# A state-space group's distance matmuls, each set of four heads one gate unit later

**Profile.** One profiled execution on the slowest core, in us unless ns is written; L12 is line 12 of the kernel. 1 busy time (PEld: TensorE's weight loads), 2 busy tenths in 40 slices (PEclk: granted clock), 3 DMA queues, 4 the chain that ended last, 5 costly groups with the idle time before them and its releaser, 6 DMA issues.

```text
span 1357.0 us, 19563 instructions
## 1 busy us (share of the span) xinstructions
PE 1242.3 (92%) x7954; PEld 720.1 (53%) x7954; DVE 570.7 (42%) x1302; ACT 282.6 (21%) x530; POOL 52.9 (4%) x43
## 2 busy tenths in 40 slices
PE   5988999998989999999799999999998789999995
PEld 2565777764644444444366655556565434444442
DVE  1534663545261223322544565787402612233224
ACT  2333223220131000000133231344100310000001
POOL 0000000000000000000000021332000000000000
PEclk9999999997989999999999999999999899999998
DMA  9503213479649999998642243344713399999970
GB/s 389 246 0 125 82 63 125 147 305 361 266 160 419 418 418 419 420 417 331 261 163 84 84 153 126 118 153 186 279 51 122 149 418 419 418 419 419 420 314 40
DMA packets 53135, 336.14 MB, mean 248 GB/s; under 512 B 5185, under 2 KB 5697, under 8 KB 15537
## 3 DMA queue, kind: packets, MB, share of 16 engines
q1 hardware_dynamic: 51664, 323.45, 59.3%
q0 software_dynamic: 1376, 11.36, 2.2%
HBM read 318.83 MB, written 15.96 MB: 247 GB/s over the span
## 4 chain that ended last, share of the span: by engine, by line
PE 81%; DVE 8%; DMA 3%; issue 3%; ACT 2%; POOL 2%; SPq 1%; DVEq 0%; ACTq 0%; PEldq 0%
PE bank L1308 24%; PE bank L698 22%; PE bank L1275 5%; PE bank L1229 5%; PE bank L1343 5%; PE bank L718 3%; PE bank L778 2%; DMA pool<-w_ada_in 2%; DMA pool<-moe_w_up_in 1%; DVE pool L2338 1%; POOL pool L643 1%; PE bank L1150 1%; PE bank L749 1%; DVE x L2446 1%; PE bank L1167 1%
## 5 line engine op out<-in xcount | busy, mean ns | idle before, releaser
L698 PE MATMUL bank<-h,pool 128*128 128x320 f32 x1280 | 365.8, 443 | 10.6 <-ACT pool L1563 3.3
L1308 PE MATMUL bank<-pool 128*32 128x512 f32 (+1 forms) x2304 | 341.0, 594 | 15.0 <-PE bank L1308 6.5
L698 PEld LDWEIGHTS bank<-h,pool 128*128 128x128 f32 x1280 | 243.4, 193 | 126.1 <-issue 26.7
L1308 PEld LDWEIGHTS bank<-pool 128*32 128x32 f32 (+1 forms) x2304 | 106.8, 118 | 229.3 <-issue 215.1
L1343 PE MATMUL bank<-pool 128*128 128x320 f32 x256 | 76.1, 441 | 9.2 <-PE bank L1308 6.7
L1275 PE MATMUL bank<-pool 128*128 128x128 f32 (+1 forms) x768 | 77.3, 278 | 0.8 <-issue 0.8
L1275 PEld LDWEIGHTS bank<-pool 128*128 128x128 f32 (+1 forms) x768 | 74.0, 190 | 3.0 <-issue 1.0
L2446 DVE SCALAR_TENSOR_TENSOR x<-bank,mod,x 128x256 f32<-128x256 f32 x64 | 30.7, 479 | 103.8 <-PE bank L1343 103.8
L2446 DVE SCALAR_TENSOR_TENSOR x<-bank,pool,x 128x256 f32<-128x256 f32 x64 | 30.7, 479 | 103.7 <-PE bank L1343 103.7
L1343 PEld LDWEIGHTS bank<-pool 128*128 128x128 f32 x256 | 46.2, 189 | 50.7 <-issue 30.9
L1229 PE MATMUL bank<-pool 128*128 128x320 f32 x256 | 69.3, 433 | 0.3 <-PE bank L1229 0.3
(11 more groups left out here) (405 smaller groups left out, 1202.8 us busy)
## 6 DMA issues: line engine op xcount, KB each, us to landing
pool<-moe_w_gate_in SPq DMA_DIRECT2D x64, 1024.0 KB, 16.7
pool<-moe_w_up_in SPq DMA_DIRECT2D x64, 1024.0 KB, 17.8
pool<-moe_w_down_in SPq DMA_DIRECT2D x64, 1024.0 KB, 14.3
pool<-w_ada_in SPq DMA_DIRECT2D x48, 1024.0 KB, 8.6
pool<-ssd_w_in_in SPq DMA_DIRECT2D x20, 1024.0 KB, 7.9
pool<-ab_w_in_in SPq DMA_DIRECT2D x16, 1024.0 KB, 22.5
pool<-ssd_state_in SPq DMA_DIRECT2D x4, 2048.0 KB, 10.3
ssd_s_out<-pool SPq DMA_DIRECT2D x4, 2048.0 KB, 9.3
```

The lines of the kernel that those rows point to most:

```text
L698: mm = pe.matmul(b[:, 0:T], ws[kk // 4][:, kk % 4, mt * P:(mt + 1) * P], rhs[:, kk * T:(kk + 1) * T], start=(kk == 0), stop=(kk == nk - 1))
L1308: mm = pe.matmul(b[at:at + w_, :], lhs(kk0 + kk)[:, at:at + w_], ws[e][:, o_:o_ + BANK], start=(first and kk == 0), stop=(last and kk == p ...
```

**Starting point.**

- median of 3 runs: 1359.41 us (1359.11 to 1364.81)
- profiled execution: 1358.92 us, span 1357.0 us
- TensorE matmul (PE) busy: 1242.3 us, 92%
- VectorE (DVE) busy: 570.7 us, 42%
- ScalarE (ACT) busy: 282.6 us, 21%
- GpSimd (POOL) busy: 52.9 us, 4%
- mean granted TensorE clock: 0.973

**Reference program.**

```python
def _ssd_scan(x, dt, a, bm, cm, s0):
    ...
    def step(s, inp):
        xc, dtc, bc, cc = inp
        cum = jnp.cumsum(dtc * a, axis=1)
        seg = jnp.exp(jnp.where(incl, cum[:, :, None] - cum[:, None, :], -jnp.inf))
        cb = jnp.einsum('btgn,bsgn->btsg', cc, bc)
        y = jnp.einsum('btsgr,bsgrp->btgrp', cb[..., None] * seg * dtc[:, None], xc)
        y = y + jnp.einsum('btgn,bgrpn->btgrp', cc, s) * jnp.exp(cum)[..., None]
        x_end = xc * (jnp.exp(cum[:, -1:] - cum) * dtc)[..., None]
        s = jnp.exp(cum[:, -1])[..., None, None] * s + jnp.einsum('bsgn,bsgrp->bgrpn', bc, x_end)
        return s, y
```

**Patch.** Within a group, the distances of the first four heads move from behind gate unit 0 to behind gate unit 1 (and behind the norm of the group before), those of the other four from behind unit 1 to behind unit 2 (in front of the states). ScalarE's exponentials move with them, since it reads its banks in TensorE's order. VectorE's and GpSimd's programs are unchanged.

```diff
                     u = SXBC + 4 * gi
                     at_unit(u, sample_reads_of, gi)
                     at_unit(u, within_tiles, gi)
-                    at_unit(u, distances_of_heads, 2 * gi)
                     if gi:
                         at_unit(u + 1, norm_of_group, gi - 1)
-                    at_unit(u + 1, distances_of_heads, 2 * gi + 1)
+                    at_unit(u + 1, distances_of_heads, 2 * gi)
                     at_unit(u + 1, first_state, gi)
+                    at_unit(u + 2, distances_of_heads, 2 * gi + 1)
                     at_unit(u + 2, states, gi)
                     amid_unit(u + 3, sample_states, gi, 0)
                     at_unit(u + 3, sample_states, gi, 1)
...
                 for gi in range(SG):
                     gate(4 * gi)
                     b_by_token()
-                    decays_of_heads(0)
                     if gi:
                         squares_of_group(gi - 1)
                     gate(4 * gi + 1)
                     if gi:
                         root_of_group(gi - 1)
-                    decays_of_heads(1)
+                    decays_of_heads(0)
                     b = bank()
                     act.activation(S0, b[:, :], ACT.Copy).then_inc(act_free, 1)
                     banks_read()
                     tell(first_state_kept)
                     gate(4 * gi + 2)
+                    decays_of_heads(1)
                     gate(4 * gi + 3)
                     banks_read()
                     tell(gates_kept)
```

**Estimate beforehand.** TensorE was taken to bound the stretch. Three groups losing about 4 us and the first gaining net 1.5 us were summed to +2.5 to +3 us: 1362.2 us, range 1356.5 to 1368.5.

**After the run.** The edit cost 0.82% of the run time.

The changed kernel takes 1372.76 us (1371.65 to 1373.72), the kernel before, run beside it, 1361.36 us: a ratio of 1.0082, 95% interval 1.0063 to 1.0101. It is 11.4 us slower. The forecast was 1362.2 us, with 1368.5 as the upper end. The profiled spans are 1369.9 and 1357.0 us.

The account below looks back on a forecast made before the run.

Parts of the forecast that it names:

- The wait for GpSimd: Second distances' waits for GpSimd's step matrices go: about 0.9 us in each of three groups, 4.7 us in the first.
- The new stall: TensorE stalls at the sample-state matmuls for the fourth bank: 1.6 us lost a group, 3 us in the first.
- the 0.3 us: At the second four, some 0.3 us of each group's 1.6 us loss is given back.
- the length of VectorE's chain: Third group: masking starts 3.2 us later than 903.80, so L2332 frees the fourth bank about 913.1, not 909.95.
- the lower clock: If the stall lowers TensorE's clock as in the first group, each adds up to 1.6 us, towards 1368 us.

**Why the prediction was wrong.**

**The cause.** Moving the second four heads' distances one unit later makes VectorE start masking (its multiplies of the exponentials by the masked C·B products) late and in the same moment as GpSimd starts the next group's step matrices. The two slow each other, TensorE stands 2.2 us for a bank at the sample-state matmuls in the middle of the group's last gate unit, waits again for the next bank, and then runs the following half of that unit at half its clock. With GpSimd's work held back until masking and the state reads behind it were done, the kernel took 1358.7 us instead of 1372.8 us, the time of the kernel before (1359.8 us beside it); with the second set alone moved it stayed at 1371.4 us.

**The wait for GpSimd: right.** The forecast said that the waits for GpSimd's step matrices go, worth 0.9 us in each of three groups and 4.7 us in the first. They went, and with the masking multiplies left out, so that nothing new stands in the way, the later three of the four groups of heads (timed from one group's first output matmul to the next one's) were 1.2 us shorter each (39.93 against 41.11 us) and the first (timed from its first sample read) 5.0 us (30.96 against 35.98), a little more than the waits.

**The new stall: found, but mis-sized.** The forecast placed it rightly, at the sample-state matmuls, which need the two PSUM banks that VectorE's state reads behind masking free (L2329 and L2332). It took for it 3 us in the first group and some 2.2 us in each of the others (net of the 0.9 us gained there 1.3 us, 4 us in all). Against the kernel with the masking multiplies left out, the changed kernel lost 5.9, 7.3, 7.3 and 2.1 us in its four groups, 22.6 us in all. Only the last group is near the forecast. Two steps failed. (Two small slips beside them: 4.7 less 3 us is 1.7 us, not the 1.5 us that the forecast put down, and the 0.3 us that each group was to get back at its second four sample-state matmuls did not come: TensorE still stands 0.30 to 0.33 us before them.)

**First, the length of VectorE's chain was carried over from the third group of the kernel before.** There GpSimd had started 1.7 us ahead of masking, and masking to L2332 took 6.15 us (903.80 to 909.95). Only its start was shifted in the sum, by 3.2 us. But GpSimd's next step matrices are released by the same exponentials, so once VectorE waits for these, both start together. Masking to L2332 then took 7.23 us (914.04 to 921.27), and 5.11 us with GpSimd held back (861.94 to 867.05). The kernel before had such a start already, in its first group, where VectorE waits for the exponentials too:

```profile
819.80 3.21 DVE L2321 TENSOR_TENSOR pool<-pool,mod 128x1024 f32<-128x1024 f32 x2 [5.23 <-ACTq L1461]
819.85 4.06 POOL L641 TENSOR_TENSOR pool<-pool 128x512 f32<-128x512 f32 x2 [4.80 <-ACTq L1461]
```

These are the 3.21 and 4.06 us of the changed kernel. There masking to L2332 took 7.37 us and was over 1.3 us before the sample-state matmuls, so it cost nothing; the forecast did not use it. Single multiplies in the third group of the changed kernel, in a narrower stretch of the timeline:

```profile
915.18 2.07 DVE L2321 TENSOR_TENSOR pool<-pool,mod 128x1024 f32<-128x1024 f32 x1
...
916.12 2.02 POOL L641 TENSOR_TENSOR pool<-pool 128x512 f32<-128x512 f32 x1
```

VectorE's second multiply takes 2.07 us where a pair takes 2.36 when GpSimd is still; GpSimd's takes 2.02 us where a pair takes 2.05 alone. Each seems to stand for the other's instruction before its own runs. The Trainium skill ("SBUF — State Buffer", section "SBUF: two separate sides") says that a VectorE instruction with two SBUF inputs and a GpSimd instruction that reads SBUF take a shared port pair in turn, whole instructions at a time. The trace agrees: the two VectorE multiplies and the two of GpSimd, 2.36 and 2.05 us alone, need 4.1 us together, close to their sum.

**Second, the lower clock was kept out of the sum, as a tail.** The forecast named it, at up to 1.6 us a stall, and gave it only the upper end of the range. By its own times TensorE came to the sample-state matmuls at 909.8 us and got the last bank at about 913.1 us, about as long as the 3.06 us that it had idled in the first group of the kernel before; there it ran at clock 0.56 afterwards. Behind the new stall TensorE ran the next half unit at clock 0.50 to 0.58 in all three groups with the longer stall: 4.11 to 4.64 us instead of 2.42, so 1.7 to 2.2 us each, and in two of them the second half of the sample-state matmuls was slow already. The Trainium skill ("TensorE: Matmul & The Clock Gate", section "What's actually happening") has a gate that sets the clock by how busy the array has been, with two levels, 1.2 and 2.4 GHz; the trace agrees, at 1.00 before the stall and 0.50 behind it in the third group.

**Which step weighed more.** Counted from the third group's first sample read, which lies 7.58 us later in the changed kernel (891.56 against 883.98), masking started 0.5 us earlier than forecast and L2332 ended only 0.6 us later. The sample-state matmuls ended 2.1 us later than forecast: 0.6 us by the chain, 0.7 us by the lower clock, and 0.8 us because those behind the last bank take 1.2 us even at full speed, where the forecast had 0.4. The half unit behind them took another 2.2 us, for which the sum had nothing. In this group the clock was the larger miss.

**The account.** In the gate units 8.6 us were gained by the waits that went. Late masking alone cost 2.07 us a group (42.00 against 39.93 us), 8.3 us in all, which is the growth of the sample-state matmuls from 1.14 to 3.21 us. GpSimd's work beside masking, with the clock that fell behind the longer stall, cost 12.7 us in all (173.39 against 160.72 us). With 1.7 us for the one group in which the clock fell even with GpSimd held back, the costs less the gain are the 14.1 us by which the gate units grew (173.39 against 159.33 us). Behind them 1.6 us came back in the profiled executions: the last norm's matmuls took 2.42 us instead of 3.98, which had run at clock 0.57.

No run separates the longer chain from the clock; the traces do. The chain was 2.12 us longer in each of three groups (7.23 against 5.11 us), 6.4 us in all. The matmuls behind it took 7.9 us more than at full speed: 1.7, 2.2 and 2.2 us in the half units, the rest in the sample-state matmuls of the second and third group. Together that is 14.3 us, against the 14.4 us of the 12.7 and the 1.7.

**What to carry to other kernels.**

A matmul that is moved to hide one wait also moves everything its result releases. Follow all of its readers to the next place where the bottleneck engine needs a buffer back, and look there for who else is released by the same signal: two engines that start together do not keep the durations that they had apart. A place where they already run together in the trace before shows what they then take. Where a new stall is about as long as one that has lowered TensorE's clock elsewhere in the same trace, the slow matmuls behind it belong into the sum and not only into the range.

**What the runs showed of the hardware.**

VectorE's float32 multiplies of two SBUF operands and GpSimd's slowed each other to nearly the sum of both, while VectorE's sample-state adds, which have one operand in PSUM, ran beside GpSimd's multiplies with neither slower (with the step matrices held back, four adds in 2.48 us as elsewhere, and two GpSimd multiplies in 2.05 us).

TensorE's clock fell behind a stall shorter than the 3.06 us of the kernel before: after 2.24 us of idle time between sample-state matmuls and a second short wait it was at 0.50 to 0.58 in three groups of three, and again in three of three with the second set alone moved. After the shorter stall with GpSimd held back (all eight matmul records in 3.21 us) it fell in one group of four, to 0.61, with the same instructions at the same distances; in the fourth group of the changed kernel, with that same stall, it stayed at 1.00.
